# State-space groups on TensorE: head pairs interleaved, and new states contracted in two row strips

**Trace summary.** The page is one execution under the profiler, slowest core; times in us unless marked ns, Lnnn a source line. Parts: engine busy times, 40 slices in busy tenths (PEclk is TensorE's granted clock), DMA queues, the critical chain, the costliest instruction groups (busy, mean ns, idle before and its releaser), DMA issues. The chain is left out here.

```text
span 1801.8 us, 36071 instructions
## 1 busy us (share of the span) xinstructions
PE 1563.0 (87%) x15115; PEld 1059.9 (59%) x15115; DVE 615.8 (34%) x1503; ACT 400.0 (22%) x1001; POOL 111.0 (6%) x187
## 2 busy tenths in 40 slices
PE   6999878888879498999954999999979959999995
PEld 3445656565556466666633766666647646666674
DVE  2250354544530311111114477777760121111112
ACT  1002254444530110110002333333321011101011
POOL 0002012222210100000020000000000010000001
PEclk9999898878989599999986999999979959999997
DMA  9284257757590679999981444444531279999993
GB/s 320 97 315 167 68 181 243 242 189 239 170 381 11 217 260 389 373 384 387 378 269 33 125 130 140 135 134 136 168 95 50 92 282 331 379 384 381 371 349 107
DMA packets 233395, 410.02 MB, mean 228 GB/s; under 512 B 14568, under 2 KB 103385, under 8 KB 233177
## 3 DMA queue, kind: packets, MB, share of 16 engines
q1 hardware_dynamic: 195952, 331.11, 52.2%
q0 software_dynamic: 14880, 48.98, 8.1%
q10 hardware_dynamic: 22396, 27.54, 5.1%
HBM read 365.95 MB, written 41.64 MB: 226 GB/s over the span
## 5 line engine op out<-in xcount | busy, mean ns | idle before, releaser
L1416 PE MATMUL bank<-ring,arena 128*32 128x256 f32 x6144 | 352.7, 386 | 34.9 <-issue 33.2
L1416 PEld LDWEIGHTS bank<-ring,arena 128*32 128x32 f32 x6144 | 243.0, 112 | 137.1 <-issue 53.8
L1932 PE MATMUL bank<-xnT,ring 128*128 128x320 f32 x768 | 217.5, 438 | 0.6 <-ACT catT L1874 0.6
L1932 PEld LDWEIGHTS bank<-xnT,ring 128*128 128x128 f32 x768 | 143.7, 191 | 63.1 <-issue 8.6
L1436 PE MATMUL bank<-ring,arena 128*32 128x256 f32 x3072 | 172.4, 380 | 5.2 <-issue 2.9
L1535 DVE TENSOR_TENSOR arena<-arena,bank 128x128 f32<-128x128 f32 x96 | 27.7, 288 | 385.3 <-ACT arena L1480 385.3
L1436 PEld LDWEIGHTS bank<-ring,arena 128*32 128x32 f32 x3072 | 116.7, 110 | 51.6 <-issue 10.3
L828 PE MATMUL bank<-ident,ring 128*128 128x128 f32 x512 | 92.5, 331 | 27.9 <-DVE ring L1004 11.7
L1480 ACT ACTIVATE arena<-bank 128x128 f32<-128x128 f32 x96 | 26.6, 277 | 372.4 <-PE bank L1416 372.4
L336 PE MATMUL bank<-ring,xnT 128*128 128x512 f32 x224 | 98.0, 595 | 0.0
L828 PEld LDWEIGHTS bank<-ident,ring 128*128 128x128 f32 x512 | 67.7, 166 | 48.8 <-DVE ring L1004 17.6
(11 more groups left out here) (359 smaller groups left out, 1911.0 us busy)
## 6 DMA issues: line engine op xcount, KB each, us to landing
ring<-in_w_expert_down SPq DMA_DIRECT2D x32, 2048.0 KB, 13.4
ring<-in_w_expert_gate SPq DMA_DIRECT2D x32, 2048.0 KB, 13.2
ring<-in_w_expert_up SPq DMA_DIRECT2D x32, 2048.0 KB, 19.1
ring<-in_cache_k SPq DMA_DIRECT2D x128, 256.0 KB, 3.3
ring<-in_cache_v POOLq DMA_DIRECT2D x128, 256.0 KB, 4.4
ring<-in_w_in_even SPq DMA_DIRECT2D x9, 2048.0 KB, 16.1
ring<-in_w_in_odd SPq DMA_DIRECT2D x16, 1024.0 KB, 10.2
arena<-x_slots ACTq DMA_DIRECT2D x32, 384.0 KB, 6.8
```

The lines of the kernel that those rows point to most:

```text
L1416: mm = pe.matmul(bank[2 + s][pair_rows(p), 0:256].rearrange("p (q n) -> p q n", q=2), x_in[par][:, k, 32 * s:32 * s + 32], w[:, :, k, P * ...
L1932: mm = pe.matmul(bank[c % 3][:, 0:NT], w[:, k, P * (c % 4):P * (c % 4) + P], xnT[:, k, 0:NT], start=(k == 0), stop=(k == KC - 1))
```

**Starting point.**

- time, median of three runs: 1804.06 us
- the profiled execution, span: 1801.8 us
- mean granted TensorE clock: 0.922
- TensorE matmul busy: 1563.0 us (87%)
- TensorE weight load busy: 1059.9 us (59%)
- VectorE busy: 615.8 us (34%)
- ScalarE busy: 400.0 us (22%)

**Computes.**

```python
def ssd_chunk(x, dt, bm, cm, s0, a):
    ...
    cb = jnp.einsum('bign,bjgn->bijg', cf, bf)
    wts = decay.reshape(b, l, l, g, r) * cb[..., None]
    xdt = (x.astype(F32) * dt[..., None]).reshape(b, l, g, r, p)
    y_intra = jnp.einsum('bijgr,bjgrp->bigrp', wts, xdt)
    s0g = s0.reshape(b, g, r, p, n)
    y_inter = jnp.einsum('bign,bgrpn->bigrp', cf, s0g) * jnp.exp(cs).reshape(b, l, g, r)[..., None]
    tail = jnp.exp(cs[:, -1:, :] - cs).reshape(b, l, g, r)[..., None]
    s_new = s0 * jnp.exp(cs[:, -1])[:, :, None, None] + jnp.einsum('bjgrp,bjgn->bgrpn', xdt * tail, bf).reshape(b, h, p, n)
    return (y_intra + y_inter).reshape(b, l, h, p), s_new
```

**Change tried.** The two heads of a pair are issued product by product, first head, second head, where before each head's three products were issued in a row. `b_diag` has 4 blocks where it had 8: the mask `bmask4`, the sum of the two halves of `bmask`, puts token B of sample b in block b mod 4. The product for samples 0 to 3 contracts over rows 0 to 31 alone and that for samples 4 to 7 over rows 32 to 63 (`pair_rows(i)` is `slice(32 * i, 32 * i + 32)`). Banks, outputs and semaphores are the same.

```diff
-        b_diag = part(0, 8, D_STATE, of=half1)
+        b_diag = part(0, 4, D_STATE, of=half1)
...
+            own(dve.tensor_tensor(bmask4[:, :], bmask[:, 0:4], bmask[:, 4:8], ALU.add))
...
                 for half in range(2):
-                    mm = pe.matmul(bank[3 + half][:, :], xtl[R, 2, P * c:P * c + P], b_diag[R, 4 * half:4 * half + 4, :],
-                                   start=True, stop=True)
+                    mine = pair_rows(half)
+                    mm = pe.matmul(bank[3 + half][:, :], xtl[mine, 2, P * c:P * c + P], b_diag[mine, :, :], start=True, stop=True)
...
-                for h in range(4):
-                    o, x, w = bank[6 + h // 2][HD * (h % 2):HD * (h % 2) + HD, :], slice(HD * h, HD * h + HD), wts[:, h, :]
-                    pe.matmul(o[:, 0:2 * P], xdt[:, 0, x], w[:, 0:2 * P], start=True, stop=False)
-                    pe.matmul(o[:, P:2 * P], xdt[:, 1, x], w[:, 2 * P:3 * P], start=False, stop=True)
-                    mm = pe.matmul(o[:, 2 * P:NT], xdt[R, 2, x], w[R, 3 * P:TRI], start=True, stop=False)
-                    if h % 2 == 1:
-                        for a in range(2):
-                            mm = pe.matmul(bank[6 + h // 2][:, SEQ + 32 * a:SEQ + 32 * a + 32], y_in[:, a, h // 2, :], pick,
-                                           start=False, stop=(a == 1))
-                        mm.then_inc(sem("y_done"), 1)
+                for c in range(2):
+                    pair = [(bank[6 + c][HD * i:HD * i + HD, :], slice(HD * (2 * c + i), HD * (2 * c + i) + HD), wts[:, 2 * c + i, :])
+                            for i in range(2)]
+                    for o, x, w in pair:
+                        pe.matmul(o[:, 0:2 * P], xdt[:, 0, x], w[:, 0:2 * P], start=True, stop=False)
+                    for o, x, w in pair:
+                        pe.matmul(o[:, P:2 * P], xdt[:, 1, x], w[:, 2 * P:3 * P], start=False, stop=True)
+                    for o, x, w in pair:
+                        pe.matmul(o[:, 2 * P:NT], xdt[R, 2, x], w[R, 3 * P:TRI], start=True, stop=False)
+                    for a in range(2):
+                        mm = pe.matmul(bank[6 + c][:, SEQ + 32 * a:SEQ + 32 * a + 32], y_in[:, a, c, :], pick,
+                                       start=False, stop=(a == 1))
+                    mm.then_inc(sem("y_done"), 1)
...
-                    ins = dve.tensor_tensor(b_diag[R], b[:, 256:384].unsqueeze(1).to_broadcast([NS, 8, D_STATE]),
-                                            bmask[:, :].unsqueeze(2).to_broadcast([NS, 8, D_STATE]), ALU.mult)
+                    ins = dve.tensor_tensor(b_diag[R], b[:, 256:384].unsqueeze(1).to_broadcast([NS, 4, D_STATE]),
+                                            bmask4[:, :].unsqueeze(2).to_broadcast([NS, 4, D_STATE]), ALU.mult)
```

More of the change, by code:

```diff
@@ L149, in build @@
         stdec = sb("stdec", [P, 4])
-        bmask = sb("bmask", [NS, 8])
+        bmask, bmask4 = sb("bmask", [NS, 8]), sb("bmask4", [NS, 4])
         small = sb("small", [P, 256])
```

**Forecast.** TensorE was taken to bound each 42.42 us state-space group; 1.7 us from new states and 1.9 within the chunk made 3.6 in each of 8 groups, 29 us, counted as 25: 1779 us, range 1771 to 1793.

**Outcome.** Change in run time: -1.3%.

The kernel took 1777.83 us after the change (median of 4 runs, 1771.35 to 1782.39) and 1803.99 us before (4 runs, 1801.5 to 1805.66): a ratio of 0.9872, 95% interval 0.9836 to 0.9909, 26 us less. Lines after: L1976 start products, L1988 new states, L1995 prompt state, L2006, L2008 and L2010 the products within the chunk, L2012 what the incoming state adds, L1933 projection.

The account below looks back on a forecast made before the run.

Parts of the forecast that it names:

- What bounds the group: One state-space group: TensorE busy for all 42.42 us, VectorE for 30.71, so a shorter TensorE stretch shortens it one for one.
- New states in two row strips: New-state products, 1.98 us a chunk: the second runs beside the first, 0.85 us less, twice, 1.7 us a group.
- Heads pair by pair: Products within the chunk: a pair issued strip against strip takes 1.15 us in place of 2.10, 1.9 us a group.
- The row that spoke for column strips: Start products: sixteen instructions take 1.07 us, 0.067 each, where two alone take 0.64, so neighbouring column strips overlap.
- The doubt about fp32: Each fp32 product's two instructions on one strip may hold up the other strip; if only half overlaps, 14 us come.
- The way to a slower kernel: Strips share nothing, shape switches cost TensorE 0.3 us more at some eight changes a group: 1823 us; slower 0.02.
- The small mask product: Mask product on VectorE, made smaller by the change: claimed to be off the path, no gain counted.
- The sum: Both terms together 3.6 us in each of 8 groups, 29 us; counted as 25 us, giving 1779 us.

**Why the prediction was right.**

The main cause: two matmuls at different strips of the TensorE array run side by side, in stretches where TensorE alone sets the pace. Side-by-side work is 3.2 of the 3.77 us that each group of 42.42 us lost, 1.70 in the new states and 1.51 within the chunk; fewer steps between kinds of product gave the other 0.55. The change took 27.4 us out of the state-space stage (366.4 to 339.0 us), and the kernel went from 1803.99 to 1777.83 us. The forecast was 1779 us, with a range of 1771 to 1793.

- **What bounds the group.** The forecast read that TensorE was busy for all 42.42 us of a group, so that what it loses the group loses. It held: after the change it is busy for 38.65 of 38.65 us. VectorE still waits for TensorE, for the new-state products up to 3.0 us where it was 5.3, and is busy for 30.18 us of the group.
- **New states in two row strips.** The forecast put the two new-state products of a head pair in different 32-row strips and expected 0.85 us less for them; they went from 1.91 to 1.06 us from start to the next product, 0.85 less. (It halved 1.98, a duration; the cost from start to start was 1.91.) With both products on one strip of 32 rows it was 1.90 us, so the rows that are left out save nothing: the second strip does. With only this edit a group took 40.71 us.
- **Heads pair by pair.** The forecast issued the two heads of a pair strip against strip, 1.15 us for both in place of 2.10, 1.9 us a group. Measured were 1.07 us for both and 2.06 a group; with only this edit a group took 40.35 us. The mechanism was named too simply, though. With two heads of the same column strip interleaved, so that neighbours share a strip, the products within the chunk still fell from 4.19 to 3.64 us; only the rest, to 2.13 us, needs different strips. So 1.51 us of this term are side-by-side work, and 0.55 come with fewer steps between kinds of product, which the forecast did not have.
- **The row that spoke for column strips.** The forecast set 0.067 us for each of sixteen start products beside 0.64 us for two products alone. These are durations, with the latency at their ends; from start to start it is 0.063 us each in four column strips of 32 (1.00 us for sixteen) and 0.24 each on one strip (0.48 for two), a quarter. The reading pointed the right way.
- **The doubt about fp32.** Each fp32 product is two instructions on one strip, and the forecast feared that the second would hold up the other strip, which would have cost half of the gain. It doesn't. Occupancy of the new-state matmuls in steps of 0.04 to 0.2 us after the change (window; its length; matmuls busy and how many; weight loads; clock; DMA):

```profile
1193.76:1193.80 0.04, 0.04 (x2) 0.04 (x2) 1.00 0.00 0
...
1194.10:1194.20 0.10, 0.10 (x2) 0.00 (x0) 1.00 0.00 0
...
1194.25:1194.30 0.05, 0.05 (x4) 0.00 (x0) 1.00 0.00 0
```

  Two matmuls are under way from the first 0.04 us, and the other two join within the next half microsecond: they run as two pairs, not as three steps. With both products on one strip the same view has a single matmul for the first 0.5 us. In time: two steps more cost 1.90 − 1.06 = 0.84 us on one strip, 0.42 a step, so three steps would have made 1.48 us, and 1.06 was measured.
- **The way to a slower kernel.** The forecast's strongest way to the other side was that strips share nothing and a switch of shape costs 0.3 us more, which would have made 1823 us. No row gave that price, and the runs went against both halves: strips overlap, and six steps fewer between kinds of product gave 0.55 us back.
- **The small mask product** (1.20 to 0.67 us on VectorE) was put off the path. In a group that held: with the new head order, the small mask product and both new-state products on one row strip a group took 40.35 us; with the new head order, the large mask product and new states over 64 rows it took 40.35 us too. In the last turn of the pipeline, which has no projection, it did not hold: TensorE's weight load for the new states waits there for the mask product (us, times), before and then after:

```profile
  PEld bank L1986: 2.0, 1
```

```profile
  PEld bank L1988: 1.2, 1
```

  From the start products to the new states that turn took 2.83 us with the new head order and the large mask product, and 2.29 after the whole change: 0.54 us, as much as the mask product lost (0.53).
- **The sum.** 3.6 us in 8 groups gave 29 us, cut to 25 for the doubt about fp32. The doubt did not come true, and something else took its place: 3.77 us went from each group between two projections, but only 1.1 us from the last turn (29.63 us before and 28.52 after, from its first product of C with B to the transposes that follow it). Seven groups of 3.77 and 1.1 make 27.5 us, beside 27.4 in the stage. That 1779 us came within 1.2 us of the median is luck in part: the mechanism gave the size, but the cut was right for another reason, and four runs of the kernel spread over 11 us.

The last turn, before (idle time ahead, two parts of the work) and then after:

```profile
1316.47:1320.79 4.32, 0.00 (x1) 0.00 (x1) 4.25 (x18) 2.33 (x4) 0.00 (x0) 0.70 0.47 136
1320.79:1338.30 17.51, 13.98 (x53) 7.95 (x54) 13.11 (x20) 6.09 (x11) 0.00 (x0) 0.60 0.37 128
1338.30:1346.56 8.26, 8.26 (x39) 4.77 (x37) 3.14 (x6) 2.22 (x3) 0.00 (x0) 0.98 0.17 48
```

```profile
1284.68:1288.99 4.31, 0.00 (x0) 0.00 (x0) 4.24 (x18) 2.33 (x4) 0.00 (x0) 0.99 0.47 135
1288.99:1303.39 14.40, 11.43 (x52) 6.87 (x52) 12.57 (x20) 5.72 (x10) 0.00 (x0) 0.62 0.22 68
1303.39:1313.65 10.26, 10.26 (x41) 5.65 (x40) 3.36 (x6) 2.59 (x4) 0.00 (x0) 0.50 0.49 162
```

In both, TensorE stands idle for 4.3 us, and then works with gaps at a mean granted clock of about 0.6, between its two levels. Before, the clock was back at 0.98 for the last 8.26 us; after, it stayed at 0.50, the 1.2 GHz level, to the end of that work. Cut at the same place in both, the first of the products within the chunk, which starts at 1337.39 us before and at 1303.39 after, the turn gained 2.20 us ahead of it (16.60 to 14.40) and lost 1.09 behind it (9.17 to 10.26), though that work holds the products that had become cheaper. With one edit alone the products within the chunk ran at the full clock again before they ended, and the turn took 28.25 us with the row strips and 27.91 with the order of the heads, 1.4 and 1.7 us less than before; the whole change could have had about 3.1 us there, an estimate from their sum, and had 1.1. Why the clock rose in one execution and not in the other wasn't tried.

On the overlap itself the Trainium skill, "TensorE: Matmul & The Clock Gate", Part 3 (packing small matmuls), says that matmuls on different strips of rows or columns run at once, and gives 3.07 times for four row strips; this case agrees for two, with 1.91 / 1.06 = 1.8 times. The Trainium skill, on the same page under "Why this matters for your kernels", also says that a single product over 32 rows takes as long as one over 128; no run here has this product over 128 rows, but 32 rows took 1.90 us where 64 took 1.91.

**What to carry to other kernels.**

Where TensorE is busy without a gap and a product uses only a part of the array's rows or columns, issue it right next to one that uses another part: two heads of 256 columns took 0.49 us together and 0.92 us when they shared a strip. The two column strips wrote one bank and the two row strips two; row strips into one bank were not tried. Shortening the contraction from 64 rows to 32 gained nothing by itself (1.91 and 1.90 us); the gain is the neighbour that moves in. Measure such an edit by its stage: over six kernels the start of the stage lay anywhere within 18 us, as much as one of these edits is worth.

**What the runs showed that was not expected.**

- Of the 2.06 us that the new order of the heads saves, 0.55 come without a second strip, only with fewer steps from one kind of product to the next (4.19 to 3.64 us).
- An fp32 product's two instructions don't keep the neighbouring strip waiting: four instructions of 512 columns cost 1.06 us where they cost 1.90 on one strip.
- The last turn gave 1.1 us where a group gave 3.77: 2.20 us were gained up to the products within the chunk and 1.09 lost from there on, where the clock stayed at the 1.2 GHz level (0.50 over 10.26 us of work) and had been back at the full clock before.
- The mask product on VectorE, off the path in a group, is on it in the last turn and gave about 0.5 us there.
